# Sixth products of the second two pairs directly behind the fifth, v weights filled beside the turns, three buffers for normed rows

## What was changed

In the down products (all four), the sixth product of the third and fourth pairs follows directly on their fifth, ahead of the fourth and third products of the second pair; the seventh of the fourth pair follows that of the third. The squares, copies and sums of ScalarE and VectorE are put in an order to match, and ScalarE copies c of the first tile ahead of its last two squares. The normed rows of FFN 1 go through three buffers instead of two, the third in a free part of `big`. The v weights are filled as soon as the sixth product of the last pair has freed their slot, ahead of the wait for the turns; b, u and the output projection stay behind it. In the last tile of the mixer's second pass, the first block of the output projection comes behind the third u projection instead of the second, and VectorE applies the norm to the first four rows ahead of the add and in two parts. In the final embedding, the square and the gain of block 6 come behind the first half of block 7. The masking of the mixing weights is moved one pair up.

```diff
--- before.py
+++ after.py
@@ -337,6 +337,15 @@
 
     def down_junk(q):
         return hmid[:, 0:4, 256 * q:256 * q + 128]
+
+    third_nbr = bigf[:, 13184:13184 + 512].bitcast(BF16).rearrange("p (k s) -> p k s", k=8)
+
+    def nbr_room(p, st, b):
+        t = turn_no(p, st, b)
+        if st != D1:
+            return nbr_t[:, t % 2, :, :]
+        i = PASSES[p].done.index(b)
+        return third_nbr if i % 3 == 2 else nbr_t[:, (t - i + i % 3) % 2, :, :]
 
     nbr_f = nbr_t[:].rearrange("p a k s -> p (a k s)").bitcast(F32)
     pT_f = bigf[:, 12672:12672 + 1152]
@@ -676,15 +685,15 @@
             pe.wait_ge(*dve_dn.done(p, st, "s1", 1, 1))
             fifth(2)
             fifth(3)
-            fourth(1)
             pe.wait_ge(*dve_dn.done(p, st, "s2", 1, 1))
             sixth(2)
+            sixth(3)
+            fourth(1)
             third(1)
             pe.wait_ge(*dve_dn.done(p, st, "s3", 1))
             seventh(2)
-            sixth(3)
+            seventh(3)
             fourth(2)
-            seventh(3)
             pe.wait_ge(*dve_dn.done(p, st, "s4", 1))
             third(2)
             fourth(3)
@@ -781,9 +790,9 @@
                 for c in range(4):
                     project(P, "u", F_U, ti, c, dve_mix.done("yb", p, ti, c))
                     if c == 1:
-                        if (p, ti) == (1, 1):
-                            out_block(P, 0)
                         statistic(P, ti, 0)
+                    if c == 2 and (p, ti) == (1, 1):
+                        out_block(P, 0)
 
         def out_block(P, b):
             p = P.idx
@@ -1091,29 +1100,44 @@
             sq22(0)
             y3(1)
             sq21(0)
+            squared(1)
             sq12(0)
-            squared(1)
+            y2(2)
+            squared(0)
+            y2(3)
             sq22(1)
-            squared(0)
             sq21(1)
-            y2(2)
+            sq12(1)
             squared(3)
-            sq12(1)
             y3(2)
-            y2(3)
+            squared(2)
+            y3(3)
             sq22(2)
-            squared(2)
             sq21(2)
-            y3(3)
+            sq22(3)
+            sq12(2)
             squared(5)
-            sq12(2)
-            sq22(3)
             sq21(3)
             squared(4)
             sq12(3)
+            if st == D1:
+                c_copies(P, 0)
             squared(7)
-            if st == D2 or p == 1:
-                squared(6)
+            squared(6)
+
+        def c_copies(P, ti):
+            p = P.idx
+            c0, w, wp, smp = P.split(ti)
+            z = z_room(P, ti)
+            for c in range(4):
+                act.wait_ge(*pe_mix.done("c", p, ti, c))
+                if c == 0 and ti >= 2:
+                    act.wait_ge(*dve_conv.done("tap0", p, ti - 2, 3))
+                b = bank_of("c", p, ti, c)
+                ins = act.activation(out=z[:, c, 2:2 + wp], in_=b[:, 0:wp], func=AF.Copy)
+                if smp:
+                    ins = act.activation(out=zs_v[:, c, :, 2:10], in_=q16(b[:, wp:w]), func=AF.Copy)
+                ins.then_inc(*act_mix.up("c", p, ti, c))
 
         def pre(P, st, b):
             p = P.idx
@@ -1169,17 +1193,8 @@
             for ti in range(P.nt):
                 c0, w, wp, smp = P.split(ti)
                 z = z_room(P, ti)
-                for c in range(4):
-                    act.wait_ge(*pe_mix.done("c", p, ti, c))
-                    if c == 0 and ti >= 2:
-                        act.wait_ge(*dve_conv.done("tap0", p, ti - 2, 3))
-                    b = bank_of("c", p, ti, c)
-                    ins = act.activation(out=z[:, c, 2:2 + wp], in_=b[:, 0:wp], func=AF.Copy)
-                    if smp:
-                        ins = act.activation(out=zs_v[:, c, :, 2:10], in_=q16(b[:, wp:w]), func=AF.Copy)
-                    ins.then_inc(*act_mix.up("c", p, ti, c))
-                if (p, ti) == (0, 0):
-                    pre(P, D1, 6)
+                if ti:
+                    c_copies(P, ti)
                 for c in range(4):
                     act.wait_ge(*dve_conv.done("z", p, ti, c))
                     ins = act.activation(out=yab[:, c, c0:c0 + wp], in_=z[:, c, 2:2 + wp], func=AF.Copy,
@@ -1217,12 +1232,12 @@
                     square(P, ti, 0, c, yab[:, c, c0:c0 + w], w)
                 if p == 1 and ti + 1 < P.nt:
                     v_squares(ti + 1)
-                if (p, ti) == (1, 1):
-                    post(P, WO, 0, nbr_t[:, turn_no(p, WO, 0) % 2, :, :])
-                    ladder(act_post, (p, WO, 0), stat_post[p, WO, 0], 1.0, D)
                 for c in range(4):
-                    if c == (2 if (p, ti) == (1, 1) else 1):
+                    if c == (0 if (p, ti) == (1, 1) else 1):
                         stat_rstd(P, ti, 0)
+                    if c == 3 and (p, ti) == (1, 1):
+                        post(P, WO, 0, nbr_t[:, turn_no(p, WO, 0) % 2, :, :])
+                        ladder(act_post, (p, WO, 0), stat_post[p, WO, 0], 1.0, D)
                     act.wait_ge(*dve_mix.done("yb", p, ti, c))
                     square(P, ti, 1, c, mixo[:, c, c0:c0 + w], w)
 
@@ -1276,10 +1291,11 @@
                     ple_rstd(P, b)
                 table(AF.Sigmoid)
             sigmoid(P, 6)
-            ple_square(P, 6)
             q = stat_ple[p, 7]
             room = bigf[:, 10240:10240 + D]
             for hf in range(2):
+                if hf:
+                    ple_square(P, 6)
                 cols = slice(512 * hf, 512 * hf + 512)
                 act.wait_ge(*pe_tok.done("gate half", p, 7, hf))
                 ins = act.activation(out=gb_cols(7, cols), in_=pair_of("gate", p, 7)[:, cols], func=AF.Sigmoid)
@@ -1499,10 +1515,11 @@
                     if s < LAST_PAIR and q == (1 if (p, ffn, s) == (0, 0, P.heads(0)) else 0):
                         weight_sum(P, ffn, s + 1, 1)
                         weight_sum(P, ffn, s + 1, 3)
-                    if (p, ffn, s, q) == (0, 0, 8, 0):
+                    if (p, ffn, s, q) == (0, 0, 7, 0):
                         dve.wait_ge(*pool_set.done("masks"))
                         dve.wait_ge(*const_in.all())
                         tt(wmT_t[:], wst_v, mask_v.unsqueeze(1).broadcast_to([128, 8, 128]))
+                    if (p, ffn, s, q) == (0, 0, 8, 0):
                         tt(wmTs_t[:].rearrange("p h (q t) -> p h q t", q=16),
                            wss_v.unsqueeze(2).broadcast_to([128, 8, 16, 8]),
                            mbd3.unsqueeze(1).broadcast_to([128, 8, 16, 8])).then_inc(*dve_const.up("wms"))
@@ -1703,42 +1720,42 @@
             s3(1)
             c22(1)
             z21(0)
+            h_odd(0)
             c12(0)
-            h_odd(0)
             s2(1)
+            z11(1)
+            normed(1)
             z12(0)
+            h_even(0)
             z22(1)
-            h_even(0)
-            normed(1)
+            normed(0)
             s4(1)
-            normed(0)
             z21(1)
+            c12(1)
             h_odd(1)
-            z11(1)
-            c12(1)
+            z12(1)
+            h_even(1)
             z11(2)
             normed(3)
-            z12(1)
             c22(2)
-            h_even(1)
             normed(2)
+            c22(3)
             z22(2)
+            c12(2)
             z21(2)
             h_odd(2)
-            c22(3)
-            z22(3)
-            c12(2)
+            z12(2)
+            h_even(2)
             z11(3)
             normed(5)
-            z12(2)
-            h_even(2)
+            c12(3)
             z21(3)
-            c12(3)
+            z22(3)
             normed(4)
             h_odd(3)
             z12(3)
+            h_even(3)
             normed(7)
-            h_even(3)
             normed(6)
 
         def scale(P, st, b, gi):
@@ -1767,11 +1784,13 @@
             g = NGAIN * p + (GMPRE if st == D1 else G2PRE)
             t = turn_no(p, st, b)
             dve.wait_ge(*act_pre.done("rstd", p, st, b))
-            if st == D1 and t >= 2:
-                dve.wait_ge(*turn_in[t % 2].done(t - 2))
+            if st == D1:
+                back = 3 if P.done.index(b) >= 2 else 2
+                if t >= back and P.done.index(b) != 2:
+                    dve.wait_ge(*turn_in[(t - back) % 2].done(t - back))
             if b == (P.done[0] if st == D1 else 0):
                 dve.wait_ge(*gain_in[g % 3].done(g))
-            stt(nbr_t[:, t % 2, :, :], k8(h_t[:, b, :]), stat_pre[p, st, b][:, 2:3],
+            stt(nbr_room(p, st, b), k8(h_t[:, b, :]), stat_pre[p, st, b][:, 2:3],
                 k8(gain(g))).then_inc(*dve_pre.up(p, st, b))
 
         def cast(P, b):
@@ -1856,10 +1875,11 @@
 
         def norm_rows(P, ti, rows):
             p = P.idx
-            if len(rows) and rows[0] == 0:
-                dve.wait_ge(*act_mix.done("rstd", p, ti, 1))
-                dve.wait_ge(*pe_mix.done("u", p, ti, 3))
             for c in rows:
+                if c % 4 == 0:
```

(20 more changed lines are left out.)

## The program it belongs to

```python
def layer(x, ...):
    # macaron half-step FFN 1
    h = x + 0.5 * rmsnorm(swiglu(rmsnorm(x, ffn1_pre_g), ffn1_w_gate, ffn1_w_up, ffn1_w_down), ffn1_post_g)
    n = rmsnorm(h, mix_pre_g)
    b_a, c_a, h_a, u, v = split(n @ w_in)               # 5 x 512 columns
    conv_out, new_conv = causal_dwconv(conv_prev, c_a * h_a, conv_w)     # 3 taps
    y_a = b_a * conv_out
    v_n = rmsnorm(v.reshape(B, L, HEADS_B, HEAD_DIM_B), v_norm_g)
    mixed = chunk_spatial_mix(v_n, w_s, b_s)            # tril(128 x 128) for each head and chunk
    y_b = u * mixed
    y = concat([rmsnorm(y_a, out_g_a), rmsnorm(y_b, out_g_b)]) @ w_out
    h = h + rmsnorm(y, mix_post_g)
    # macaron half-step FFN 2
    h = h + 0.5 * rmsnorm(swiglu(rmsnorm(h, ffn2_pre_g), ffn2_w_gate, ffn2_w_up, ffn2_w_down), ffn2_post_g)
    gate = sigmoid(h @ ple_w_gate)
    return h + rmsnorm(gate * (p_emb @ ple_w_proj), ple_post_g), new_conv, v_cur
```

## The kernel as it stood

| | |
|---|---|
| time, median of 3 (lowest, highest) | 1224.24 us (1221.85, 1227.87) |
| the profiled execution | 1223.07 us, span of its slowest core 1222.0 us |
| spans of the eight cores | 1212.2 to 1222.0 us |
| mean granted TensorE clock | 0.994 to 0.997 |
| PE busy | 1193.0 us, 98% |
| DVE, ACT, POOL busy | 900.7, 601.7, 98.3 us (74%, 49%, 8%) |
| DMA queue of GpSimd (weights) | 92.35 MB, 45.1% of 16 engines |
| chain that ended last | PE 81%, DMA 6%, DVE 6%, ACT 4%, issue 3% |

### One profiled run, no edit

One profiled execution on the slowest core, in us unless ns is written; L12 is line 12 of the kernel. 1 busy time (PEld: TensorE's weight loads), 2 busy tenths in 40 slices (PEclk: granted clock), 3 DMA queues, 4 the chain that ended last, 5 costly groups with the idle time before them and its releaser, 6 DMA issues.

```text
span 1222.0 us, 22757 instructions; the slowest of 8 cores (1212.2 to 1222.0 us)
## 1 busy us (share of the span) xinstructions
PE 1193.0 (98%) x6872; PEld 655.1 (54%) x6872; DVE 900.7 (74%) x1372; ACT 601.7 (49%) x1365; POOL 98.3 (8%) x190
## 2 busy tenths in 40 slices
PE   8999999999999999999999999999999999999996
PEld 6577774445545677764444444444444464444443
DVE  3377866878689677766778576778777876766987
ACT  3345553455448355542368245425644645443357
POOL 2010011001100001020010010110011000101000
PEclk9999999999999999999999999999999999999999
DMA  9499547138924534465469975493399164448353
GB/s 210 91 216 206 86 71 120 30 67 150 180 54 69 113 70 73 86 104 97 70 146 254 255 148 94 71 155 52 54 187 174 36 108 83 83 82 141 68 95 138
DMA packets 89078, 140.14 MB, mean 115 GB/s; under 512 B 58368, under 2 KB 58624, under 8 KB 88448
## 3 DMA queue, kind: packets, MB, share of 16 engines
q0 software_dynamic: 26016, 92.35, 45.1%
q1 hardware_dynamic: 62944, 46.33, 14.7%
HBM read 206.03 MB, written 9.51 MB: 176 GB/s over the span
## 4 chain that ended last, share of the span: by engine, by line
PE 81%; DMA 6%; DVE 6%; ACT 4%; issue 3%; DVEq 0%; POOL 0%; ACTq 0%; SPq 0%; POOLq 0%
PE ps L516 35%; PE ps L600 19%; PE ps L464 5%; PE ps L459 5%; PE ps L588 5%; PE ps L702 4%; DMA ring<-w 3%; PE ps L751 2%; DMA nT<-nbr 2%; PE ps L637 2%; DVE h L1368 1%; DVE nT L1368 1%; PE ps L828 1%; DMA h<-xT 1%; PE ps L489 1%
## 5 line engine op out<-in xcount | busy, mean ns | idle before, releaser
L516 PE MATMUL ps<-nT,ring 128*128 128x288 bf16 (+1 forms) x1632 | 268.5, 317 | 1.9 <-ACT zsc L948 1.7
L600 PE MATMUL ps<-ring,big 128*128 128x512 bf16 x1056 | 230.8, 379 | 2.3 <-ACT nT L1001 1.7
L516 PEld LDWEIGHTS ps<-nT,ring 128*128 128x128 bf16 x1632 | 158.8, 98 | 95.3 <-issue 5.1
L516 PE MATMUL ps<-ring 128*128 128x288 bf16 (+1 forms) x1224 | 205.3, 317 | 0.3 <-ACT big L948 0.3
L2067 POOL DMA_DIRECT2D ring<-w x174 | 93.0, 543 | 1056.1 <-PE ps L516 400.9
L600 PEld LDWEIGHTS ps<-ring,big 128*128 128x128 bf16 x1056 | 103.2, 98 | 127.0 <-issue 3.4
L1371 DVE TENSOR_TENSOR ring<-ring 128x1024 bf16<-128x1024 bf16 (+3 forms) x176 | 141.3, 831 | 21.2 <-DMA ring<-w 17.2
L516 PEld LDWEIGHTS ps<-ring 128*128 128x128 bf16 x1224 | 119.1, 98 | 69.8 <-issue 2.4
L1371 DVE TENSOR_TENSOR zsc<-ps,zsc 128x288 f32<-128x288 f32 (+2 forms) x224 | 120.5, 555 | 47.4 <-PE ps L516 20.1
L948 ACT ACTIVATE zsc<-ps 128x288 f32<-128x288 f32 (+1 forms) x204 | 95.8, 473 | 72.3 <-PE ps L516 51.3
L702 PE MATMUL ps<-nT,ring 128*128 128x384 bf16 (+1 forms) x608 | 113.9, 346 | 3.4 <-DMA ring<-w 2.8
(11 more groups left out here) (155 smaller groups left out, 1296.9 us busy)
## 6 DMA issues: line engine op xcount, KB each, us to landing
ring<-w POOLq DMA_DIRECT2D x166, 512.0 KB, 11.2
h<-x SPq DMA_DIRECT2D x17, 512.0 KB, 18.9
gains<-gain SPq DMA_DIRECT2D x12, 512.0 KB, 7.0
y<-big SPq DMA_DIRECT2D x12, 512.0 KB, 12.8
h<-xT SPq DMA_DIRECT2D x2, 1536.0 KB, 13.8
ring<-w POOLq DMA_DIRECT2D x8, 256.0 KB, 8.6
big<-xT POOLq DMA_DIRECT2D x1, 2048.0 KB, 8.3
big<-xT SPq DMA_DIRECT2D x1, 2048.0 KB, 26.4
```

What stands on the lines that cost most here:

```text
L516: ins = pe.matmul(out, weight[:, m, 128 * k:128 * k + 128], tokens[:, k0 + k, :], start=(start and k == 0), stop=(k == 3), skip_group_chec ...
L600: ins = pe.matmul(bank_ap(bank), lhs(k), quarter(p, ffn, name, k, k + 1), start=(start and k == 0), stop=(k == HK - 1), skip_group_check=True)
```

## Measured

New time over old: 1.0096, so slower.

The changed kernel takes 1234.68 us (median of 6) against 1222.73 us before (median of 6): 1.0096 of the time before, 95% interval 1.0081 to 1.0111. It is slower by 1%, where 0.57% faster was forecast.

A forecast was written before the change was run, and what follows sets the result against it. TensorE, busy for 98% of the span, was taken to bound the kernel, so only idle time could be given back. 9.5 us of waits less about 2.5 us for held turns gave 7 us: 1217.3 us, range 1211 to 1224.

The forecast's parts named there:

- the idle time of PE around the two mixers: Around the mixers in both passes: PE's waits can be given back, 9.5 us together, all on the path setting the end.
- the b and u weights: First pass: PE waits 2.8 us for these weights, whose fills stand behind the last turn and behind v's.
- a late copy: First pass: PE waits 1.7 us for y3, the last pair's third copy, made late by ScalarE; it moves up.
- the c copies: Second pass: PE waits 1.8 us for ScalarE's copies of c, which stand behind squares; they move up.
- a bank: Second pass: PE waits 1.6 us where the next gate products need VectorE to empty a bank.
- v's weights: Second pass: PE waits 0.8 us for these weights; the change fills them ahead of the turns.
- a norm: Second pass: PE waits 0.8 us for the norm ahead of the first output block; the norm starts earlier.
- the early v fill was needed for b and u: With v filled ahead of the turns, b and u should land about one fill earlier, against a 2.8 us wait.
- the fill would hold one more turn in each pass by up to 7.3 us: Each pass: the v fill holds one more turn by up to 7.3 us, from turns of 10.38 and 3.04 us.
- three buffers keep VectorE from stalling: Both passes: three buffers keep VectorE from stalling on a turn held by up to 7.3 us.
- PE would lose 1 to 3 us, and in the first pass only: First pass: block 2's turn has little room ahead of the c projections, so PE loses 1 to 3 us there.
- The strongest way to the other side: Held turns reach PE fully in both passes, 2 times 7.3 against 9.5 us: about 1229 us; slower by over 0.5%, chance 0.06.

## Afterwards

### Why the prediction was wrong

The forecast was 1217.3 us, 0.57% faster; the kernel became 0.96% slower. The cause is the move of the v fill ahead of the wait for the turns: with that fill put back behind the turns and all the rest kept, the kernel takes 1215.35 us, 0.9941 of before (0.9918 to 0.9965), and with that move alone made in the old kernel it is 1.004 of before (1.0023 to 1.0057). Where it stands now it meets the second pass's first turn together with the h fill, and that turn took 20.9 to 23.5 us on four cores, where it takes 8.3 to 10.3 us with the fill put back. So the move costs 1.6% with the rest of the change (1.0096 against 0.9941) and 0.4% without it. The new order of products has its part in that: it frees v's slot sooner, so that the v fill follows the h fill by 4.75 us, where in the old kernel with the move alone it is 11.87 us.

**That the idle time of PE around the two mixers could be given back: right in kind, and short in the second pass.** Six waits were named, 9.5 us in all: 2.8 us for the b and u weights, 1.7 us for a late copy, 1.8 us for the c copies, 1.6 us for a bank, 0.8 us for v's weights and 0.8 us for a norm. None of them is left on the changed kernel's slowest core. With the v fill behind the turns the kernel gained 0.59% by the ratio, 7.2 us of the 1220.72 us that the kernel before took beside it. By the table below the stretch of the first pass gained 6.1 us and that of the second none (109.9 against 109.3 us). The sum fell short in the second pass, where a wait of 2.2 us for a turn, with 1.7 us of slower matmuls behind it, took the place of the 1.8 us for the c copies.

**That the early v fill was needed for b and u: wrong.** With v behind the turns, the 2.8 us wait for those weights went all the same: no wait of PE above 0.2 us is left in that stretch. The rest of the change let the last turn end sooner (the v, b and u fills left GpSimd at 273.0 us in place of 282.6 on the slowest cores; counted from where the table below starts, after 59.9 us in place of 65.0), and that is enough to bring the weights in time. Whether the new order or the third buffer did it, no run separates. The early fill bought nothing that the rest of the change had not bought already.

**That the fill would hold one more turn in each pass by up to 7.3 us: the failed step.** The term was taken from the one turn that stood beside one fill, 10.38 against 3.04 us, and added as if a second fill would hold a second turn. In the second pass both fills fell on the same turn: the h fill went out 0.49 us ahead of it and the v fill 4.75 us behind the h fill. With all of the v fill there that turn took 20.9 to 23.5 us on four cores, with half of it 13.2 to 16.9 us on four, and with none of it 8.3 to 10.3 us on all eight. The other four cores of the changed kernel had the same two fills at the same distances, and their turn took 8.5 to 11.6 us, hardly more than without the v fill: the two fills are needed for the long turn, as the runs with less show, but are not enough for it. Nor did three buffers keep VectorE from stalling, as had been forecast: it comes back to the turn's buffer three rows later, and on the slowest core of each it waited 8.6 us with all of the fill there, 2.0 us with half and not at all with none. In the first pass it did not wait.

**That PE would lose 1 to 3 us, and in the first pass only: mis-sized, and the wrong pass.** PE's time from a fixed product of FFN 1's down product (in the first pass the sixth of the first pair, in the second the one behind the fourth pair's fifth) to the start of the long run of the output projection, on the slowest core of each kernel:

| stretch | before | changed | fill put back |
|---|---|---|---|
| first pass | 138.0 us | 138.2 us | 131.9 us |
| second pass | 109.3 us | 124.9 us | 109.9 us |

The early fill cost 6.3 us in the first pass (3.2 us of wait for a turn, 2.9 us of slower c and h projections) and 15.0 us in the second (12.0 us of waits where there are 2.2 us without it, and some 5 us of slower matmuls). Some 3 us of the sum come back in the rest of the span, 1231.7 against 1213.1 us. The first pass was expected to be the tight one, because block 2 is turned there just ahead of the c projections. But there two turns shared the fills between them: block 1's, issued at 233.31 us just ahead of the h fill at 233.84, was out of the way in 7.1 us, and block 0's, at 240.45 with the v fill out since 238.59, took 12.8 us. In the second pass one turn, the first, had both.

**A term that was left out: the clock.** The forecast priced waits alone. A wait of 5.4 us in front of the last down product was followed by a granted clock of 0.50 of 2.4 GHz, so was the next one, of 4.3 us, and the 64 matmuls of c behind that took 16.81 us in place of 13.97. About 8 us of the 21 us lost were not waits but matmuls at the lower clock.

**The strongest way to the other side was the right one, and too cheap.** It had the held turns reach PE in full in both passes and came to 1229 us at a chance of 0.06 for slower by over 0.5%. In kind that is what happened: with the fill early PE lost 6.3 and 15.0 us in the two passes. Its price, 2 times 7.3 us, was again one fill for one turn and no clock.

On how a turn and a fill share the queues, the Trainium skill, "DMA: Bandwidth & Descriptors", section "Queues, rings and completion order", says that each DMA engine goes round between the queues that have work for it, a packet at a time. By that a turn beside a fill is slowed and not blocked, and adding a second fill does not simply add its length. The traces show the slowing (10.4 us beside one fill, up to 23.5 us beside two, 3.0 us alone), and on core 0 the long turn landed at 863.57 us, ahead of the v fill at 864.2 us or later; how the packets interleave they do not show. It stays open why just one core of each neighbouring pair (0 and 1, 2 and 3, 4 and 5, 6 and 7) had the turn of over 20 us and the other one of 8.5 to 11.6 us. In each pair it was the core that issued its h fill later, by 4.2 to 8.5 us, each counted from its own first instruction. In all six executions of the changed kernel one core of each pair took longer than the other, by 13.4 to 23.2 us, and not always the same one. For 4 us of the long turn the queues of core 0 moved 23 GB/s though they were busy for 0.86 of the time, and more again behind that (stretch, its length and PE's busy time, then PEclk, DMA share, GB/s):

```profile
850.00:854.00 4.00, 4.00 (x20) 1.00 0.86 23
854.00:862.00 8.00, 6.34 (x30) 1.00 0.89 109
```

That the two cores compete for something is an inference; no run here left one of them idle.

### What to carry to other kernels

A transfer moved into a quiet-looking stretch must be priced by what is in flight there after the change, not before: lay the new issue times beside each other first, and if two bulk fills then meet one small latency-bound transfer, take the slowest case of all cores and not the mean. Before moving a load earlier to cure a wait, ask whether the rest of the change already cures it; here the wait for the weights hung on the last turn, and an earlier last turn was enough. And count a PE gap of some microseconds twice, once as the wait and once as the matmuls behind it at the lower clock.

### What the runs showed of the hardware that was not expected

- A DMA transpose of 128 x 1024 bf16 lands in 3.0 us at best, the longest beside one 2 x 512 KB weight fill in 5.7 to 10.4 us, and with a second fill 4.75 us behind the first in 20.9 to 23.5 us on half of the cores and in 8.5 to 11.6 us on the others.
- The same program on the same data sizes then ran, in the profiled execution, in two groups of cores, 1207.1 to 1212.4 us and 1226.8 to 1231.7 us, one of each neighbouring pair in each group. The kernel before shows such a gap as well, 5.7 to 8.7 us within each pair.
- After gaps of 5.4 and 4.3 us, PE ran 64 matmuls of 128 x 512 in 16.81 us, at a granted clock of 0.50 for the first 5 us or so, 20% slower than the 13.97 us without a gap of more than 1 us.
